# A ring of one and two thirds experts in a mixer-plus-experts kernel: second slot for the first matrix, two experts in flight, 32 KB runs

## The edit

- The arena is split. The mixer's tiles move into what becomes the second slot of w1; a smaller `state` holds the rest. Some tiles now share a place (`u` and `u_rest`, `lc` and `lg`, `sg` and `act`, the two rows of gains).
- The ring has two slots for w1 (experts alternate) and one for w2. Expert 1's w1 is loaded in the mixer stage, each half once the tiles under it are dead.
- A load of w1 is 4 MB, four rows of 8 KB side by side on a partition (a 32 KB run), where it was 2 MB with 16 KB runs; expert 2 alone has four loads of 2 MB.
- The queue's order in the loop is w1(x), w2(x-2), w1(x+1), w2(x-1), and TensorE's is first layer of x, second layer of x-2. The turn of the activation of x-1 lies inside the first layer of x, the combination of x-3 too. After the loop the second layers of experts 30 and 31 are left.
- The dummy rounds before expert 0 (zeroed `y` and `cab`) go.

```diff
+SLOT_W1 = KC * 2 * DM
+SLOT_W2 = KC * DM
+RING_W = 2 * SLOT_W1 + SLOT_W2
...
-W1_LOADS, W1_ROWS = 4, 2
+W1_LOADS, W1_ROWS = 2, 4
 W2_LOADS, W2_ROWS = 2, 4
...
+            def load_w1(x, slot, j):
+                rows = slice(j * W1_ROWS * P, (j + 1) * W1_ROWS * P)
+                sp.dma_start(w1[slot][:, j * W1_ROWS:(j + 1) * W1_ROWS, :],
+                             w_exp_in[0, x, rows, :].rearrange("(p b) n -> p b n", b=W1_ROWS)).then_inc(w1_in[slot][j], 16)
...
+            def reload_w1(i, x, slot):
+                sp.wait_ge(w1_used, 3 * i - 4)
+                load_w1(x, slot, 0)
+                sp.wait_ge(h_ready[1], i - 1)
+                load_w1(x, slot, 1)
+
+            def reload_w2(i, e):
+                sp.wait_ge(w2_used, i)
+                load_w2(e, 0)
+                sp.wait_ge(y_done, i)
+                load_w2(e, 1)
+
             def one_round(r):
-                with sp.Fori(0, EXPERTS) as e:
-                    i = r * EXPERTS + e
-                    for j in range(W1_LOADS):
-                        if j < W1_LOADS - 1:
-                            sp.wait_ge(w1_used, (W1_LOADS - 1) * i + j + 1)
-                        else:
-                            sp.wait_ge(psum_full, full("rg1"))
-                            sp.wait_ge(h_ready[1], i + 1)
...
+                i0 = r * EXPERTS
+                if isinstance(r, int):
+                    sp.wait_ge(psum_full, full("rv1"))
+                    load_w1(0, 0, 0)
+                    sp.wait_ge(psum_full, full("rg1"))
+                    load_w1(0, 0, 1)
+                    sp.wait_ge(psum_full, full("pv1"))
+                    sp.wait_ge(freed["dve"], drained("rg1"))
+                    load_w1(1, 1, 0)
+                    sp.wait_ge(psum_full, full("rT1"))
+                    sp.wait_ge(rows_ready, 2)
+                    load_w1(1, 1, 1)
+                    sp.wait_ge(wout_half_used, 1)
+                    load_w2(0, 0)
+                    sp.wait_ge(psum_full, full("out3"))
+                    load_w2(0, 1)
...
+                for q in range(4):
+                    if q < 3:
+                        sp.wait_ge(w1_used, 3 * i0 + q + 1)
+                    else:
+                        sp.wait_ge(h_ready[1], i0 + 1)
+                    load_third_w1(q)
+                with sp.Fori(0, EXPERTS - 4, 2) as e:
+                    reload_w1(i0 + e + 3, e + 3, 1)
+                    reload_w2(i0 + e + 1, e + 1)
+                    reload_w1(i0 + e + 4, e + 4, 0)
+                    reload_w2(i0 + e + 2, e + 2)
+                reload_w1(i0 + EXPERTS - 1, EXPERTS - 1, 1)
+                for e in range(EXPERTS - 3, EXPERTS):
+                    reload_w2(i0 + e, e)
...
+                with pe.Fori(0, EXPERTS // 2 - 2) as pair:
+                    e = 2 * pair + 2
+                    x = e + 2
+                    first_layer(i0 + x, g0 + x, 0, w1_in[0], even0 + pair + 2, added=i0 + e - 1, turned=i0 + x - 1,
+                                gates_of=i0 + e)
+                    output_bias(i0 + e)
+                    second_layer(i0 + e, 0)
+                    first_layer(i0 + x + 1, g0 + x + 1, 1, w1_in[1], odd0 + pair + 3, added=i0 + e, turned=i0 + x,
+                                gates_of=i0 + e + 1)
+                    output_bias(i0 + e + 1)
+                    second_layer(i0 + e + 1, 1)
+
+                turn_act(i0 + EXPERTS - 1)
+                for e in (EXPERTS - 2, EXPERTS - 1):
+                    i = i0 + e
+                    pe.wait_ge(y_ready, i)
+                    pe.wait_ge(cab_ready, i)
+                    pe.wait_ge(comb_added, 2 * i - 2)
+                    combine(0, CB)
+                    output_bias(i)
+                    pe.wait_ge(comb_added, 2 * i - 1)
                     combine(1, CB)
...
+                    turn_gates(i)
+                    second_layer(i, e % 2)
```

More of the change, by code:

```diff
@@ L41 @@
 MASKED = -1e30
[L44 to L47, removed]
+CONST_COLS = [("ident", P), ("ones", P), ("slot_ids", 2 * SLOTS), ("expert_ids", EXPERTS),
+              ("piece_row", EXPERTS + 2), ("stack", EXPERTS),
+              ("before", P), ("causal", P), ("cos", TT * 64), ("sin", TT * 64), ("negsin", TT * 64),
+              ("decay", RET_HEADS * 384), ("own_head", FOX_HEADS)]
 CONST_AT = {}
@@ L53 @@
 CONST_W = _n
+KEPT_W = CONST_AT["before"][0]
+HALVES_W = CONST_AT["cos"][0]
 def constant_table():
@@ L264, in build @@
         xT = area("xT", KC, SLOTS)
-        gm, lc, lg, sg, act, y = (area(n) for n in ("gm", "lc", "lg", "sg", "act", "y"))
-        actT, cab = area("actT", 4, P), area("cab", TT, P)
+        gm, lc, sg, y = (area(n) for n in ("gm", "lc", "sg", "y"))
+        actT, cab = area("actT", 2, 4, P), area("cab", TT, P)
         gs = area("gs", TT, 2 * SLOTS)
[L268 to L272, removed]
+        gain = area("gain")
+        result = ring[:, 0:TT * DM].rearrange("p (t d) -> p t d", t=TT)
+        w1 = [ring[:, s * SLOT_W1:(s + 1) * SLOT_W1].rearrange("p (k n) -> p k n", k=KC) for s in range(2)]
+        w2 = ring[:, 2 * SLOT_W1:].rearrange("p (k n) -> p k n", k=KC)
         def chunk_ap(name):
@@ new lines, in load_w1, with load_third_w1 @@
+            def load_w1(x, slot, j):
+                rows = slice(j * W1_ROWS * P, (j + 1) * W1_ROWS * P)
+                sp.dma_start(w1[slot][:, j * W1_ROWS:(j + 1) * W1_ROWS, :],
+                             w_exp_in[0, x, rows, :].rearrange("(p b) n -> p b n", b=W1_ROWS)).then_inc(w1_in[slot][j], 16)
+            def load_third_w1(q):
+                j, half = divmod(q, 2)
+                rows = slice(j * W1_ROWS * P, (j + 1) * W1_ROWS * P)
+                sp.dma_start(w1[0][:, 2 * q:2 * q + 2, :],
+                             w_exp_in[0, 2, rows, :].rearrange("(p b) n -> p b n", b=W1_ROWS)[:, 2 * half:2 * half + 2, :])                     .then_inc(w1_third_in[q], 16)
@@ new lines, in load_w2 @@
+            def load_w2(e, j):
+                rows = slice(j * W2_ROWS * P, (j + 1) * W2_ROWS * P)
+                sp.dma_start(w2[:, j * W2_ROWS:(j + 1) * W2_ROWS, :],
+                             w_exp_out[0, e, rows, :].rearrange("(p b) n -> p b n", b=W2_ROWS)).then_inc(w2_in[j], 16)
+            def reload_w1(i, x, slot):
[3 more added lines that the diff above has]
+                load_w1(x, slot, 1)
@@ L634, in out_chunk @@
                 for n in range(2):
[L635 removed]
+                    ins = mm(bank(f"out{2 * t + n}"), mixT[:, t, OUT_ORDER[j], :],
                              w2[:, j, n * NW:(n + 1) * NW], start=(j == 0), stop=(j == KC - 1))
@@ L736, in combine, with first_layer @@
                 ins.then_inc(comb_done, 1)
+            def first_layer(i, g, slot, landed, times, added=None, turned=None, gates_of=None):
+                pe.wait_ge(xT_ready, g + 1)
+                after(pe, lc_ready, i)
+                for k in range(KC):
+                    if k % (KC // len(landed)) == 0:
+                        pe.wait_ge(landed[k * len(landed) // KC], 16 * times)
+                    for n in range(2):
+                        for half in range(2):
+                            cols = slice((2 * n + half) * NW, (2 * n + half + 1) * NW)
+                            ins = mm(psum[half * 64:half * 64 + 64, H0 + n, :], xT[:, k, :], w1[slot][:, k, cols],
+                                     start=(k == 0), stop=(k == KC - 1))
+                        if k == KC - 1:
+                            ins.then_inc(h_ready[n], 1)
+                    if k % 2 == 1 and k < KC - 1:
+                        ins.then_inc(w1_used, 1)
+                    if k == 2 and added is not None:
+                        pe.wait_ge(y_ready, added + 1)
+                        pe.wait_ge(cab_ready, added + 1)
+                        after(pe, comb_added, 2 * added)
+                        combine(0, CB)
+                    if k == 3:
+                        pe.wait_ge(row_h_ready, i + 1)
+                        for n in range(2):
+                            for half in range(2):
+                                cols = slice((2 * n + half) * NW, (2 * n + half + 1) * NW)
+                                ins = mm(psum[half * 64:half * 64 + 64, H0 + n, :], row_h[:, :],
+                                         bias_rows[0:3 * EXPERTS, cols], start=False, stop=False)
+                        ins.then_inc(row_h_used, 1)
+                    if k == 4 and added is not None:
+                        pe.wait_ge(comb_added, 2 * added + 1)
+                        combine(1, CB)
+                    if k == 5:
+                        pe.wait_ge(sel_ready, g + 2)
+                        gather()
+                    if k == 6 and turned is not None:
+                        turn_act(turned)
+                    if k == 6 and gates_of is not None:
+                        turn_gates(gates_of)
@@ new lines, in turn_act, with turn_gates @@
+            def turn_act(i):
+                pe.wait_ge(a_ready, i + 1)
```

(136 more changed lines are left out.)

282 lines of the change are left out of this document (98 added, 184 removed).

## The program it belongs to

```python
D_MODEL = 1024; SEQ = 256; N_EXPERTS = 32; TOP_K = 4      # all float32
def reference(x, ...):
    u = rms_norm(h, norm_mix_g)                 # h = x, 256 rows of 1024
    rq, rk, rv, rg, fq, fk, fv, fz = split(u @ w_in)       # 1024 x 3592
    mix = concat([retention(...), forgetting_attention(...)])
    h = h + mix @ w_out                          # 1024 x 1024
    h = h + moe(rms_norm(h, norm_ffn_g), ...)
    return rms_norm(h, norm_final_g)

def moe(x, w_router, b_router, w1, b1, w2, b2):
    top_val, top_idx = top_k(x @ w_router + b_router, 4)
    gates = softmax(top_val)
    # for each expert e and the rows that chose it:
    h = x @ w1[e] + b1[e]                        # w1[e]: 1024 x 2048, 8.39 MB
    y = clamped_swiglu(h) @ w2[e] + b2[e]        # w2[e]: 1024 x 1024, 4.19 MB
    out[rows] += gate * y
```

## Baseline

| | |
|---|---|
| median of 3 runs | 1110.83 us (1110.53 to 1113.5) |
| profiled execution, its time | 1111.21 us |
| its span | 1109.4 us |
| TensorE matmul busy | 1013.4 us (91%) |
| VectorE, ScalarE busy | 274.0 us (25%), 174.7 us (16%) |
| moved by DMA | 427.60 MB, mean 385 GB/s |
| chain that ended last, by engine | DMA 51%, PE 44%, DVE 3%, ACT 1%, issue 1% |
| w1 transfers | 128 of 2048 KB, 25.1 us from issue to landing |
| w2 transfers | 64 of 2048 KB, 22.7 us from issue to landing |

### Its profile

How to read it: one execution, slowest core, us unless ns; L and a number is a source line. 1 busy time by engine, 2 the same in 40 slices (tenths; PEclk the granted TensorE clock), 3 DMA queues, 4 the chain that set the end, 5 groups by cost and what they waited for, 6 DMA issues and landing times.

```text
span 1109.4 us, 14549 instructions
## 1 busy us (share of the span) xinstructions
PE 1013.4 (91%) x5916; PEld 392.5 (35%) x5916; DVE 274.0 (25%) x538; ACT 174.7 (16%) x293; POOL 15.7 (1%) x28
## 2 busy tenths in 40 slices
PE   8999988999999999999999999999999999999995
PEld 4445543333333333333332333333333333333331
DVE  2354343222222222111222221222222222111224
ACT  2234132111111111110111111111101111110111
POOL 0110000000000000000000000000000000000000
PEclk9999999999999999999999999999999999999998
DMA  9933546999999999999999999999999999999993
GB/s 343 360 117 128 213 152 276 398 429 429 428 429 429 428 429 428 427 430 428 427 431 428 427 431 428 427 431 428 427 431 428 427 431 428 427 431 427 428 431 145
DMA packets 40379, 427.60 MB, mean 385 GB/s; under 512 B 5936, under 2 KB 6256, under 8 KB 15568
## 3 DMA queue, kind: packets, MB, share of 16 engines
q1 hardware_dynamic: 39440, 425.12, 91.3%
q0 software_dynamic: 768, 2.25, 0.8%
q10 hardware_dynamic: 160, 0.07, 0.0%
HBM read 426.36 MB, written 1.05 MB: 385 GB/s over the span
## 4 chain that ended last, share of the span: by engine, by line
DMA 51%; PE 44%; DVE 3%; ACT 1%; issue 1%; SPq 0%; DVEq 0%; ACTq 0%
DMA ring<-in_w_exp_in 50%; PE psum L757 19%; PE psum L498 9%; PE psum L801 6%; PE psum L735 3%; PE psum L635 2%; PE psum L726 1%; PE psum L483 1%; ACT arena L829 1%; PE psum L788 1%; DVE arena L1277 1%; DVE arena L1283 1%; DVE arena L1279 1%; PE psum L774 0%; DMA g_rows<-in_norm_mix_g 0%
## 5 line engine op out<-in xcount | busy, mean ns | idle before, releaser
L757 PE MATMUL psum<-ring,arena 128*64 128x512 f32 x2048 | 470.7, 597 | 29.0 <-DMA ring<-in_w_exp_in 28.3
L757 PEld LDWEIGHTS psum<-ring,arena 128*64 128x64 f32 x2048 | 137.0, 136 | 309.2 <-issue 236.0
L801 PE MATMUL psum<-ring,arena 128*64 128x512 f32 x1024 | 226.8, 595 | 15.0 <-ACT arena L829 15.0
L1246 DVE TENSOR_TENSOR acc<-acc,psum 128x1024 f32<-128x1024 f32 x66 | 80.3, 1218 | 443.2 <-PE psum L735 443.2
L801 PEld LDWEIGHTS psum<-ring,arena 128*64 128x64 f32 x1024 | 70.7, 137 | 150.5 <-issue 127.9
L829 ACT ACTIVATE arena<-psum 128x512 f32<-128x512 f32 (+1 forms) x140 | 72.3, 542 | 299.7 <-PE psum L801 221.2
L959 ACT ACTIVATE arena<-arena 128x512 f32<-128x512 f32 x32 | 20.1, 630 | 516.8 <-DVE arena L1275 516.8
L498 PE MATMUL psum<-ring,arena 128*128 128x512 f32 x224 | 98.1, 596 | 0.0
L1275 DVE TENSOR_SCALAR arena<-psum 128x512 f32<-128x512 f32 x32 | 22.1, 692 | 279.9 <-PE psum L757 279.9
L735 PE MATMUL psum<-arena 64*128 64x512 f32 x264 | 74.2, 640 | 0.7 <-ACT arena L829 0.7
L498 PEld LDWEIGHTS psum<-ring,arena 128*128 128x128 f32 x224 | 42.5, 192 | 51.2 <-issue 50.8
(11 more groups left out here) (178 smaller groups left out, 310.9 us busy)
## 6 DMA issues: line engine op xcount, KB each, us to landing
ring<-in_w_exp_in SPq DMA_DIRECT2D x128, 2048.0 KB, 25.1
ring<-in_w_exp_out SPq DMA_DIRECT2D x64, 2048.0 KB, 22.7
ring<-in_w_in SPq DMA_DIRECT2D x6, 2048.0 KB, 15.5
ring<-in_w_out SPq DMA_DIRECT2D x2, 2048.0 KB, 12.3
ring<-in_w_in SPq DMA_DIRECT2D x4, 512.0 KB, 7.5
const<-in_table SPq DMA_DIRECT2D x1, 1077.0 KB, 14.2
acc<-in_x SPq DMA_DIRECT2D x2, 512.0 KB, 4.4
out<-arena SPq DMA_DIRECT2D x4, 256.0 KB, 2.1
```

The source lines that it names most:

```text
L757: ins = mm(psum[half * 64:half * 64 + 64, H0 + n, :], xT[:, k, :], w1[:, k, cols], start=(k == 0), stop=(k == KC - 1))
L801: ins = mm(psum[half * 64:half * 64 + 64, Y, :], lhs, w2[:, k, half * NW:(half + 1) * NW], start=False, stop=(k == KC - 1))
L1246: v.tensor_tensor(acc[:, t, :], acc[:, t, :], psum[:, at:at + 2, :].rearrange("p b n -> p (b n)"), ALU.add).then_inc(comb_added, 1)
```

## On the chip

The kernel now needs 0.6% less time.

The changed kernel takes 1105.47 us in the median of 5 runs (1103.45 to 1105.95), against 1111.1 us before (5 runs). The ratio is 0.994 with a 95% interval of 0.9925 to 0.9956: faster by 5.6 us, where 17 us were forecast. The profiled execution's span is 1103.7 us, against 1109.4 us.

A forecast was written before the change was run, and what follows sets the result against it. The prediction took the arrival of the experts' weights as the bound. From 1110.8 us it took 19.6 and 1.8 (early bytes) and 4 (rate), added 8.5 (end): 1093.9, predicted as 1094 us, between 1084 and 1102.

The forecast's parts named there:

- bytes moved early: Expert 1's w1, 8.39 MB, flows into the mixer's quiet stretch, 19.6 us gained; a fuller 415 GB/s stretch adds 1.8 us.
- The end: After expert 31's w1: three w2 loads alternate with second layers through one slot; last half 8 to 9 us later, 8.5 counted.
- What bounds the experts: From 250 us on, weight arrival bounds the experts: 29.3 us per expert at 429 GB/s, against about 26.7 us of TensorE's work.
- a stretch that had moved 415 GB/s: The deeper ring fills this stretch, which moved 415 GB/s instead of 429; worth 1.8 us.
- The longer runs: w1 loads: at about 18 ns fixed cost per run, 32 KB runs give 8 us; half counted, 4 us.
- The sum: Whole kernel: 1110.8 - 19.6 - 1.8 - 4 + 8.5 = 1093.9 us.
- The strongest way to end slower: In the loop, 32 KB runs or alternating w2 loads idle the queue over 1 us per expert, 32 us in all, giving 1122 us.

## Looking back

### Why the prediction was wrong

The main cause: the second slot does bring the weights forward, by 16.3 us at the start of the last expert, but the pipeline that comes with it gives 10.6 us of that back at the end, where TensorE has three second layers left after the last first layer instead of one. A further 5.9 us never arrived, as the queue stood idle behind a load at its head. The forecast was 1094 us (1084 to 1102); the kernel took 1105.5 us. The forecast had 21.4 us for bytes moved early, where 12.8 us were there; that is 8.6 us of the 11.6 us between the sum of 1093.9 us and the measured time. The end is 2.1 us of it, the rate 0.6 us, and the kernel before, which took 0.3 us more in the larger set of runs, the rest. Point by point:

- **What bounds the experts.** It was said that from 250 us on the arrival of weights bounds the loop and not TensorE. Right for the loop: between 500 and 700 us the DMA share is 1.00 at 431 GB/s, TensorE is busy for 185 of 200 us, and it waits for w1 twice in each expert. Wrong for the changed kernel's first experts: from 196 to 250 us TensorE is busy for 54.0 of 54 us, from 250 to 300 us for 49.1 of 50.
- **The bytes moved early.** 19.6 us were counted for expert 1's w1 and 1.8 us for a stretch that had moved 415 GB/s, 21.4 us together, and all were taken as kept. This is the step that failed. By 160 us the changed kernel is ahead by 7.3 MB, 17 us (278 and 245 GB/s in the two stretches of 80 us, against 282 and 150); by 250 us by 8.1 MB, 19 us; but by 300 us by only 5.5 MB, 12.8 us. The stretch from 275 to 285 us, with shares of 0.32 and 0.51, took 5.9 us. There TensorE is the slower one: an expert takes it 26.6 us, but it starts behind, and it does the first layer of expert 4 before the second of expert 2, so that 44.6 us pass between the second layers of experts 1 and 2. The load at the head of the queue, w2 of expert 3, waits for the second of them, and w1 of expert 6 behind it can't pass, though half of its slot has been free since 266 us. With w1 put ahead of w2 in the queue for ten experts the idle stretch vanished and the kernel took 1102.0 us. With expert 1's w1 not loaded in the mixer it vanished too, and the kernel took 1116.4 us. So the early load is worth 11 to 13 us, rather 11, and not 19.6. The forecast looked at the queue only in its steady state, where a w2 load is issued well before its turn (it lands 19.7 us after its issue, of which its own bytes take 4.9), and not at the first experts, where the queue runs dry before the slot is free. The 415 GB/s became 416 GB/s and no more; why wasn't found. Whether a distance of two that is set up without two first layers in a row would keep the 5.9 us was not tried.
- **The longer runs.** 4 us were counted, half of the 8 us that a fixed cost of 18 ns for each run would give. The effect is there and its size was near, 3.4 us by the medians: with 16 KB runs again the kernel took 1108.9 us and the loop fell from 431 to 428 GB/s. But that the half was right is luck. The reasons given for halving were a doubt about the stretch and one about whether long runs stay whole, and neither gives a factor of two. The fixed cost of 18 ns was too large: an expert took 0.16 us less with 16 runs fewer on each of the 16 DMA engines, an estimate of 10 ns a run, if nothing but the runs differs. The 18 ns had been worked out from the first 80 us, in which 2736 of 11788 packets are under 512 B. The Trainium skill, "DMA: Bandwidth & Descriptors", section "Where 436 GB/s comes from", puts the ceiling of the fabric at 435.2 GB/s. The traces agree with a ceiling of that kind: over 200 us or more, 428 to 431 GB/s is all that any loop here reached. The same section gives about 358 GB/s as one core's half of its HBM's bandwidth and says that this side binds for transfers from HBM. On the one core that runs here it doesn't: 431 GB/s come from HBM for over 700 us, and the measurement decides.
- **The end.** 8.5 us of loss were counted and 10.6 us measured. That the size was near is luck, as the mechanism was not the one forecast: each w2 waiting in its single slot for the second layer before. With the last two w2 in a free slot, all weights had landed by 1071 us, and the stretch from the last expert's first layer on still took 51.4 us instead of 54.3. The slot is 2.9 us of the 10.6. With the combinations moved inside the second layers as well the stretch took 50.0 us, so 6.3 us were still lost. The chain is TensorE's: with the free slot 21.0 us of first layer, three second layers of 7.0 to 7.1 us, and two gaps of 4.6 us with combinations and waits on VectorE and ScalarE. The kernel before needed 29.5 us for this stretch. The changed kernel needs 24.8 us more, and has only 6.3 MB = 14.7 us more of weights still to come when the stretch begins; that is 10.1 of the 10.6 us, and the other 0.5 us come after it.
- **The sum.** Worked out again with what was measured: 12.8 us ahead at 300 us, 3.4 us by the rate, 10.6 us lost at the end. 1111.1 - 12.8 - 3.4 + 10.6 = 1105.5 us, which is the time measured. The part about 12.8 us is read from the trace of DMA bytes; that the 5.9 us missing in it come from the queue's order is shown by the run with the other order, and the 3.4 us by the run with 16 KB runs. That two of the three second layers at the end are due to the pipeline's distance of two experts is read from the traces; a kernel with a distance of one was not tried.
- **The strongest way to end slower** was an idle queue of 1 us in each expert. It didn't happen: the share in the loop is 1.00, and the idle stretch comes once. The 1122 us named for it don't follow either: 32 us on top of the sum of 1093.9 us are 1126 us.

What both losses cost together: with w1 ahead of w2 for ten experts, the last two w2 in the free slot and the combinations inside the second layers the kernel took 1098.9 us, inside the range that had been forecast.

### What to carry to other kernels

A deeper ring is worth its bytes only as long as the queue isn't stopped. In a queue that issues in order, look at the first experts, not at the steady state: name the load at the head, what frees its slot, and which loads behind it could go. Look above all at the place where the compute engine's lag is set up, as there one kind of slot isn't freed for a whole step. A pipeline that lets the second step lag by two also leaves that many second steps after the last weight of the first; count that chain on the compute engine against the transfers still to come, before counting the slot. And take the lead in bytes at two or three points of the trace (after the prologue, in the loop, at the last item): where it shrinks is where the gain goes.

### What the runs showed of the hardware

TensorE's granted clock fell in some executions where the engine had just waited. Between 1080 and 1085 us of the changed kernel it was 0.66 in the mean, that is 3.4 us at the lower level of 1.2 GHz and the rest at 2.4 GHz. Before that TensorE had waited for weights, ScalarE and VectorE (idle 1.10, 0.70 and 0.99 us).

```profile
1080.00:1085.00 5.00, 5.00 (x16) 1.52 (x18) 1.22 (x1) 0.38 (x1) 0.00 (x0) 0.66 0.81 334
```

From the combination at 1079.90 us to the end of the last second layer the changed kernel took 10.1 us, and 8.5 us with the last two w2 in the free slot, where the clock stayed at 1.00. Little of these 1.6 us was lost by the clock alone: with the other order of the queue, where the clock stayed at 1.00 too, the last second layer waited 1.04 us for its weights instead, and the stretch from the last expert's first layer on took 53.9 us, against 54.3.

In the kernel without the early w1 the first 32 matmuls of expert 0 took 9.78 us, against 7.09 us in the changed kernel, at a clock of 0.50, the lower level:

```profile
170.97 9.78 PE L801 MATMUL psum<-ring,state 128*64 128x512 f32 x32 [0.89 <-ACT state L934]
```

```profile
170.00:175.00 5.00, 4.11 (x12) 1.40 (x12) 1.48 (x7) 0.60 (x1) 0.00 (x0) 0.50 0.00 0
```

Both have the same idle gaps ahead (1.95 and 0.9 us). The kernel with 16 KB runs has the changed kernel's mixer, and its clock fell there as well (9.85 us). So whether the clock falls there differs between executions. It had a cost: expert 1's w1 is asked for after the first 16 of these matmuls, which was at 177.42 us, 6.5 us after the first of them began, with the queue idle from 170 to 175 us. In the kernel before the same took 3.8 us (170.61 to 174.43 us). That is up to 2.6 us by which a lower clock on TensorE held back the queue.
